# An already tuned kernel for one block (S5, pooling, short convolution, mixture of experts): order and operand places in the mixer's first part

### Which function is being tuned?

```python
def s5_mixer(u, lam_re, lam_im, b_re, b_im, c_re, c_im, d_skip, log_step, w_glu, b_glu):
    ...
    step = jnp.exp(log_step.astype(f32))[:, None]
    mag = jnp.exp(lr * step)
    ar = mag * jnp.cos(li * step)
    ai = mag * jnp.sin(li * step)
    ...
    bbar_r = kr[..., None] * bre - ki[..., None] * bim
    bbar_i = kr[..., None] * bim + ki[..., None] * bre
    bu_r = jnp.einsum('blgh,gph->blgp', ug, bbar_r)
    bu_i = jnp.einsum('blgh,gph->blgp', ug, bbar_i)
    ...
    _, _, h_r, h_i = lax.associative_scan(_complex_linear_combine, (a_r, a_i, bu_r, bu_i), axis=1)
    y = (jnp.einsum('blgp,ghp->blgh', h_r, c_re.astype(f32))
         - jnp.einsum('blgp,ghp->blgh', h_i, c_im.astype(f32)))
    y = y.reshape(bsz, L, SSM_WIDTH) + d_skip.astype(f32) * uf
    z = jax.nn.gelu(y)
    out = z * jax.nn.sigmoid(z @ w_glu.astype(f32) + b_glu.astype(f32))
    return out.astype(u.dtype)

def reference(x, norm_mix, w_in, ...):
        hn = rmsnorm(x, norm_mix[l])
        proj = hn @ w_in[l]
        u, p, bg, cg, hv = jnp.split(proj, splits, axis=-1)
        y_ssm, y_pool, y_conv = s5_mixer(u, ...), pool_mixer(p, ...), short_conv_mixer(bg, cg, hv, ...)
        ...
        x = x + mixed @ w_out[l]
        x = x + moe_ffn(rmsnorm(x, norm_ffn[l]), ...)
    return rmsnorm(x, final_norm)
```

### What does the change do?

- First loads: x and the u part of `w_in` come in three parts (k 0 to 1, 2 to 3, 4 to 7) instead of two, the state parameters needed first (`ld_lam`) ahead of the rest, and ScalarE runs a Square on a constant ahead of its first real work.
- The sum of squares of x: eight accumulating matmuls with `ones` on TensorE instead of three GpSimd additions and one matmul. The scale `rcq` is reduced before its square root instead of after it.
- Input matrices: `bbar` and the temporary `t4` are in PSUM, and the work is done in four quarters per part of 512 elements, each with its own signal, with the scale factors' work between the quarters. GpSimd builds `hc` with a subtraction and `pw_neg` instead of negated copies of C; its temporary is in `xn`.
- TensorE: projection 1 comes after three of the eight transposes, and projections 2, 3 and 4 after V; K, V and the transposes come without projections between them. ScalarE's and GpSimd's orders follow.
- The scan reads the coefficients `a8` from PSUM.

```diff
-        tmp_p = at(acc, 0, 1024)
-        bbar = [at(acc, 1024 + 256 * i, 256) for i in range(2)]
-        c_pos = [at(prm, S_CR + 256 * i, 256) for i in range(2)]
-        c_neg = [at(acc, 1536 + 256 * i, 256) for i in range(2)]
+        bbar = [ps[:, 3, 256 * i:256 * i + 256] for i in range(2)]
+        c_ri = [at(prm, S_CR + 256 * i, 256) for i in range(2)]
+        hc_tmp = at(xn, 1024, 1024)
...
+        k_split = ((0, 2), (2, 4), (4, 8))
+        front = [None, None]
...
-            for n, (src, k) in enumerate(front):
-                if n < 2:
-                    sync.dma_start(at(xn, 1024 * n, 1024), x_t[:, 1024 * n:1024 * n + 1024]).then_inc(s.ld_xt[n], 16)
+            for m, (k0, k1) in enumerate(k_split):
+                sync.dma_start(at(xn, TOK * k0, TOK * (k1 - k0)), x_t[:, TOK * k0:TOK * k1]).then_inc(s.ld_xt[m], 16)
+                sync.dma_start(r3(at(ring, 512 * k0, 512 * (k1 - k0)), k1 - k0),
+                               w_in_k[:, k0:k1, 0:512]).then_inc(s.ld_wu[m], 16)
+            for n in range(2, FRONT_LOADS):
+                src, k = front[n]
...
             tt = nc.gpsimd.tensor_tensor
 
 
-            pool.wait_ge(s.sq_x, 2)
-            link(tt(sqx[:, 0:4], sqx[:, 0:4], sqx[:, 4:8], ALU.add))
-            link(tt(sqx[:, 0:2], sqx[:, 0:2], sqx[:, 2:4], ALU.add))
-            tt(sqx[:, 0], sqx[:, 0], sqx[:, 1], ALU.add).then_inc(s.sq_sum, 1)
-
-
+            pool.wait_ge(s.ld_cs, 16)
+            pool.wait_ge(s.sq_x, 3)
             pool.wait_ge(s.pow_ready, 1)
-            pool.wait_ge(s.ld_cs, 16)
-            pool.wait_ge(s.ss_x, 1)
-            n8 = 8
-
...
-            for g0 in (0, n8):
-                t3 = tmp_p.rearrange("p (g j h) -> p g j h", g=n8, j=L8)
-                for part, (a, b) in enumerate(((c_pos[0], c_neg[1]), (c_neg[0], c_neg[1]))):
-                    o = hc[part].rearrange("p (g j h) -> p g j h", g=NP, j=L8)[:, g0:g0 + n8]
-                    tt(o, of_c(a, g0), of_pow(part, g0), ALU.mult)
-                    link(tt(t3, of_c(b, g0), of_pow(1 - part, g0), ALU.mult))
-                    last = tt(o, o, t3, ALU.add)
...
+
+            def build_hc(g0, part):
+                t3 = hc_tmp.rearrange("p (g j h) -> p g j h", g=8, j=L8)
+                pr, pi = pw[:, 0, 1:9, g0:g0 + 8], (pw[:, 1, 1:9, g0:g0 + 8], pw_neg[:, :, g0:g0 + 8])[part]
+
+                def of_pow(a):
+                    return a.rearrange("p j g -> p g j").unsqueeze(3).to_broadcast([P, 8, L8, H])
+
+                def of_c(c):
+                    return r3(c, NP)[:, g0:g0 + 8, :].unsqueeze(2).to_broadcast([P, 8, L8, H])
+                o = hc[part].rearrange("p (g j h) -> p g j h", g=NP, j=L8)[:, g0:g0 + 8]
+                tt(o, of_c(c_ri[0]), of_pow((pr, pi)[part]), ALU.mult)
+                link(tt(t3, of_c(c_ri[1]), of_pow((pi, pr)[part]), ALU.mult))
+                return tt(o, o, t3, ALU.subtract)
+            for g0 in (0, 8):
+                for part in range(2):
+                    link(build_hc(g0, part))
             pool.wait_ge(s.gbt_full, 8)
             pool.wait_ge(s.k_full, 1)
             nc.gpsimd.memset(at(arena, 2048, 4096), 0.0).then_inc(s.toep_zero, 1)
+            pool.wait_ge(s.v_full, 2)
+            nc.gpsimd.memset(acc[:, :], 0.0).then_inc(s.sz_zero, 1)
 
 
             pool.wait_ge(s.ld_cst, 16)
...
         def _(act):
             link = linker(act, s.act_step)
             A = nc.scalar.activation
+            act.dma_start(prm[:, 0:S_BR], ssm[:, 0:S_BR]).then_inc(s.ld_lam, 16)
             act.dma_start(col[:, 0:V_RB], cols[:, 0:V_RB]).then_inc(s.ld_vec, 16)
-            act.dma_start(prm[:, 0:S_CR], ssm[:, 0:S_CR]).then_inc(s.ld_ssm, 16)
-
-            for i in range(2):
-                act.wait_ge(s.ld_xt[i], 16)
-                if i == 0:
+            act.dma_start(prm[:, S_BR:S_CR], ssm[:, S_BR:S_CR]).then_inc(s.ld_ssm, 16)
+            act.wait_ge(s.eps_ready, 1)
+            A(ff_sd, epsc, ACT.Square)
+
+            for m, (k0, k1) in enumerate(k_split):
+                act.wait_ge(s.ld_xt[m], 16)
+                if m == 0:
                     act.wait_ge(s.ld_vec, 16)
-                for k in range(4 * i, 4 * i + 4):
+                for k in range(k0, k1):
                     A(xg[:, k, :], xt[:, k, :], ACT.Copy, scale=at(col, V_NM + k, 1)).then_inc(s.xg_ready, 1)
-                A(sqx[:, 4 * i:4 * i + 4, :], xt[:, 4 * i:4 * i + 4, :], ACT.Square).then_inc(s.sq_x, 1)
+                A(sqx[:, k0:k1, :], xt[:, k0:k1, :], ACT.Square).then_inc(s.sq_x, 1)
             act.wait_ge(s.angle, 1)
             A(trig_sc, trig_sc, ACT.Sin).then_inc(s.trig, 1)
             act.wait_ge(s.ss_x, 1)
-            act.wait_ge(s.eps_ready, 1)
             A(rb_x[:, :], ps[:, 6, 0:TOK], ACT.Sqrt, bias=epsc[:, 0:1], scale=1.0 / D).then_inc(s.sd_x, 1)
+            act.wait_ge(s.ssq_ready, 1)
+            A(sdq, rcq, ACT.Sqrt, bias=epsc[:, 0:1], scale=1.0 / D).then_inc(s.sdq_ready, 1)
 
 
             act.wait_ge(s.unit_used, 1)
...
+            act.wait_ge(s.ut_full, 1)
+            A(bdn[:, :], ps[:, 6:8, :], ACT.Copy).then_inc(s.u_ready, 1)
...
+            act.wait_ge(s.v_full, 1)
+            A(vbuf[:, 64:].rearrange("p (c r g) -> p r g c", c=NC, r=2)[:, 0], v_src(0), ACT.Copy).then_inc(s.v_out, 1)
+
             act.wait_ge(s.pads, 1)
             act.wait_ge(s.proj_full, 1)
             for k in range(2):
...
-            dve.wait_ge(s.ld_ssm, 16)
+            dve.wait_ge(s.ld_lam, 16)
...
-            dve.wait_ge(s.sq_sum, 1)
-            dve.wait_ge(s.ld_cs, 16)
-            TS(at(acc, 1536, 512), at(prm, S_CR, 512), -1.0, None, ALU.mult)
-            TS(at(prm, S_KI, 512), at(prm, S_KI, 512), -1.0, None, ALU.mult)
+            dve.wait_ge(s.ld_ssm, 16)
...
-
-            dve.wait_ge(s.sd_x, 1)
             dve.wait_ge(s.ld_cst, 16)
-            picked = r3(at(arena, 14336, 256), L8)
-            link(TT(picked, r3(rb_x[:, :], L8), diag32.unsqueeze(1).to_broadcast([P, L8, NC]), ALU.mult))
-            link(v.tensor_reduce(rcq, picked, AX_X, ALU.add))
-            v.reciprocal(rcq, rcq).then_inc(s.rcq_ready, 1)
-            dve.wait_ge(s.rcq_ready, 1)
-
-
-            for g0 in (0, 8):
-                t4 = spf.rearrange("p (g t h) -> p g t h", g=8, t=L8)
+            TT(dsk, at(col, V_DS, 4).unsqueeze(2).to_broadcast([P, 4, H]),
+               diag16.unsqueeze(1).to_broadcast([P, 4, H]), ALU.mult)
+            dve.wait_ge(s.ld_cs, 16)
+            TS(at(prm, S_KI, 512), at(prm, S_KI, 512), -1.0, None, ALU.mult)
+            TS(pw_neg, pw[:, 1, 1:9, :], -1.0, None, ALU.mult).then_inc(s.pow_ready, 1)
+            dve.wait_ge(s.pow_ready, 1)
+
+            def scaled_sum():
+                dve.wait_ge(s.sd_x, 1)
+                picked = r3(at(arena, 14336, 256), L8)
+                link(TT(picked, r3(ps[:, 6, 0:TOK], L8), diag32.unsqueeze(1).to_broadcast([P, L8, NC]), ALU.mult))
+                v.tensor_reduce(rcq, picked, AX_X, ALU.add).then_inc(s.ssq_ready, 1)
+
+            def scaled_root():
+                dve.wait_ge(s.sdq_ready, 1)
+                v.reciprocal(rcq, sdq).then_inc(s.rcq_ready, 1)
+
+            def gbt_out(n):
+                dve.wait_ge(s.gbt_full, 2 * n + 2)
+                v.tensor_copy(gbt[:, 4 * n:4 * n + 4, :, 1, :],
+                              ps[:, (1, 7)[n % 2], :].rearrange("p (g e s) -> p g e s", g=4, e=2)).then_inc(s.gbt_dve, 1)
+
+            def build_gb(n):
+                g0 = 4 * n
+                t4 = ps[:, 5, :].rearrange("p (g t h) -> p g t h", g=4, t=L8)
 
                 def of_pow(r):
-                    return pw[:, r, 0:8, g0:g0 + 8].rearrange("p t g -> p g t").unsqueeze(3).to_broadcast([P, 8, L8, H])
+                    return pw[:, r, 0:8, g0:g0 + 4].rearrange("p t g -> p g t").unsqueeze(3).to_broadcast([P, 4, L8, H])
 
                 def of_b(r):
-                    return bb[r][:, g0:g0 + 8, :].unsqueeze(2).to_broadcast([P, 8, L8, H])
+                    return bb[r][:, g0:g0 + 4, :].unsqueeze(2).to_broadcast([P, 4, L8, H])
                 for r in range(2):
-                    o = gb[r].rearrange("p (g t h) -> p g t h", g=NP, t=L8)[:, g0:g0 + 8]
+                    o = gb[r].rearrange("p (g t h) -> p g t h", g=NP, t=L8)[:, g0:g0 + 4]
                     TT(o, of_b(0), of_pow(r), ALU.mult)
                     link(TT(t4, of_b(1), of_pow(1 - r), ALU.mult))
-                    last = TT(o, o, t4, ALU.add if r else ALU.subtract)
-                    if (g0, r) == (8, 1):
-                        last.then_inc(s.gb_ready, 1)
-                        dve.wait_ge(s.gb_ready, 1)
-                    else:
-                        link(last)
-
-
+                    TT(o, o, t4, ALU.add if r else ALU.subtract).then_inc(s.gb_ready, 1)
+                    dve.wait_ge(s.gb_ready, 2 * n + r + 1)
+
+            build_gb(0)
+            scaled_sum()
+            build_gb(1)
+            scaled_root()
+            build_gb(2)
+            build_gb(3)
             dve.wait_ge(s.xg_ready, NK)
```

(141 more changed lines are left out.)

### Where does the old version spend its time?

One profiled execution on the slowest core, in us unless ns is written; L12 is line 12 of the kernel. 1 busy time (PEld: TensorE's weight loads), 2 busy tenths in 40 slices (PEclk: granted clock), 3 DMA queues, 4 the chain that ended last, 5 costly groups with the idle time before them and its releaser, 6 DMA issues.

```text
span 1083.5 us, 13409 instructions
## 1 busy us (share of the span) xinstructions
PE 982.3 (91%) x5490; PEld 407.2 (38%) x5490; DVE 304.3 (28%) x581; ACT 118.0 (11%) x202; POOL 61.2 (6%) x40
## 2 busy tenths in 40 slices
PE   7568999999999999899998989898989999898986
PEld 6455653434343433242323323242323232332323
DVE  6959541222222212021222211221202122211123
ACT  3023520000000000000000000000000000000002
POOL 2953100000000000000000000000000000000000
PEclk9879999999999999999999999999999999999999
DMA  9607459999999999999999999999999999999994
GB/s 352 263 1 273 168 235 415 429 428 428 428 429 429 428 429 428 429 427 429 428 428 429 428 429 428 428 429 428 428 429 428 428 428 429 428 428 429 428 428 168
DMA packets 34231, 422.05 MB, mean 390 GB/s; under 512 B 3744, under 2 KB 3744, under 8 KB 9504
## 3 DMA queue, kind: packets, MB, share of 16 engines
q1 hardware_dynamic: 32704, 417.88, 91.2%
q0 software_dynamic: 512, 2.36, 0.6%
q10 hardware_dynamic: 992, 1.49, 0.5%
HBM read 419.48 MB, written 1.05 MB: 388 GB/s over the span
## 4 chain that ended last, share of the span: by engine, by line
PE 54%; DMA 35%; DVE 10%; issue 1%; DVEq 0%; ACT 0%; SPq 0%; ACTq 0%
DMA ring<-w_dn 35%; PE ps L1347 18%; PE ps L1367 17%; PE ps L1334 6%; PE ps L1420 5%; PE ps L1380 2%; PE ps L1116 1%; DVE arena L814 1%; DVE arena L1021 1%; DVE arena L854 1%; DVE arena L815 1%; DVE arena L816 1%; DVE arena L856 1%; PE ps L1128 1%; PE ps L1262 1%
## 5 line engine op out<-in xcount | busy, mean ns | idle before, releaser
L1347 PE MATMUL ps<-ring,arena 128*64 128x512 f32 x1536 | 342.6, 596 | 20.8 <-DMA ring<-w_gu 20.8
L1347 PEld LDWEIGHTS ps<-ring,arena 128*64 128x64 f32 x1536 | 105.1, 137 | 235.7 <-issue 199.8
L1367 PE MATMUL ps<-ring,arena 128*64 128x512 f32 x768 | 175.4, 598 | 10.5 <-DMA ring<-w_dn 10.5
L1026 DVE TENSOR_SCALAR arena<-ps 128x512 f32<-128x512 f32 x32 | 22.1, 692 | 465.0 <-PE ps L1347 465.0
L1347 PE MATMUL ps<-arena 128*64 128x512 f32 x512 | 115.9, 594 | 14.9 <-DMA arena<-w_gu 14.9
L1367 PEld LDWEIGHTS ps<-ring,arena 128*64 128x64 f32 x768 | 52.1, 136 | 110.8 <-issue 92.1
L1021 DVE COPY arena<-ps 64x512 f32<-64x512 f32 x32 | 22.2, 694 | 193.1 <-PE ps L1367 193.1
L1420 PE MATMUL ps<-arena 128*128 128x512 f32 x128 | 59.1, 605 | 14.0 <-DVE arena L1021 14.0
L1347 PEld LDWEIGHTS ps<-arena 128*64 128x64 f32 x512 | 35.7, 137 | 91.7 <-issue 66.2
L1334 PEld LDWEIGHTS ps<-arena,xn 128*128 128x128 f32 x544 | 62.0, 192 | 13.4 <-issue 13.4
L1334 PE MATMUL ps<-arena,xn 128*128 128x128 f32 x544 | 65.2, 278 | 0.0
(11 more groups left out here) (254 smaller groups left out, 561.9 us busy)
## 6 DMA issues: line engine op xcount, KB each, us to landing
ring<-w_gu SPq DMA_DIRECT2D x96, 2048.0 KB, 35.2
ring<-w_dn SPq DMA_DIRECT2D x48, 2048.0 KB, 30.0
arena<-w_gu SPq DMA_DIRECT2D x32, 2048.0 KB, 34.3
arena<-w_dn SPq DMA_DIRECT2D x16, 2048.0 KB, 34.4
ring<-w_in SPq DMA_DIRECT2D x6, 1024.0 KB, 16.8
ring<-w_out SPq DMA_DIRECT2D x4, 1024.0 KB, 17.8
xn<-x_t SPq DMA_DIRECT2D x2, 512.0 KB, 6.8
ring<-w_glu SPq DMA_DIRECT2D x1, 1024.0 KB, 18.1
```

Of the source, the lines that this page charges most:

```text
L1026: TS(gsb, ps[:, 2 + 2 * i, :], LIMIT, None, ALU.min).then_inc(s.g_ready, 1)
L1347: last = mm(ps[64 * h:64 * h + 64, 2 + 2 * e + b, :], xtg[:, k, 64 * e:64 * e + 64], r3(slot(n), 2)[:, k % 2, FE * b + 512 * h:FE * b + 51 ...
L1367: last = mm(ps[64 * h:64 * h + 64, Y_BANK[e], :], act_t[e][:, (kf % 4) * P + (kf // 4) * 64:(kf % 4) * P + (kf // 4) * 64 + 64], r3(slot(n ...
```

### How fast was the old version?

| | before |
|---|---|
| median of 3 runs | 1086.72 us (1085.89 to 1086.82) |
| the profiled execution | 1085.82 us, span 1083.5 us |
| PE busy | 982.3 us (91%) |
| DVE, ACT, POOL busy | 304.3, 118.0, 61.2 us |
| DMA | 422.05 MB, mean 390 GB/s |
| chain that ended last | PE 54%, DMA 35%, DVE 10% |

### Did it help?

Run time went down by 2.7%.

The changed kernel takes 1057.75 us (1057.52 to 1058.1, 4 runs) against 1086.71 us: a ratio of 0.973, with a 95% interval of 0.9718 to 0.9741, or 29.0 us less. The profiled execution took 1057.53 us (span 1055.6 us), that of before 1085.82 us (1083.5 us).

The account below looks back on a forecast made before the run. The prediction took a chain of dependent work in the mixer as the bound, before a DMA-bound expert stream. The scan's start 30 us earlier, less 6 us given back on TensorE, made 24 us: 1063 us, range 1056 to 1070 us.

Parts of the forecast that it names:

- The builds: VectorE building input matrices in the mixer: 24 halves at 0.69 us, 16.5 us, from near 23.5 to near 41.5 us.
- The scan: Mixer scan: starts near 52 us instead of 82.7 us, 30 us earlier, with two projections of 3.6 us off its path.
- TensorE behind it: Projections 2 to 7 run beside the scan; TensorE reaches the state products near 81.5 us, giving back 6 of 30 us.
- The other side: PSUM operands wait for GpSimd as SBUF ones do: builds take 44 us, scan starts near 78 us, kernel 1089 us.

Follow-up runs that it names:

- the front: Changed kernel with x and w_in loads in halves, state parameters in one load, no early Square, sums of squares by GpSimd: 1059.87 us.

### Why was the prediction right?

**The main cause.** Of the 29.0 us, 20.3 us hang on one thing: VectorE no longer stands still beside GpSimd while it builds the input matrices, since each of its instructions there has an operand in PSUM. With only `bbar` and the temporary put back in SBUF the kernel took 1078.09 us instead of 1057.75 us. A build of 512 elements then took 1.9 to 2.7 us while GpSimd ran and 0.68 us after it had ended, against 0.69 us throughout with an operand in PSUM. The 20.3 us are the worth of PSUM in the new order: with SBUF operands the 24 halves took 38.6 us, more than the old kernel's twelve whole builds (32.6 us), since each of GpSimd's twelve instructions held up one of them, and PSUM brings them to 17.3 us.

The Trainium skill has this in "SBUF — State Buffer", section "SBUF: two separate sides": a GpSimd instruction and a VectorE instruction with two SBUF inputs (or in a two-port mode) share a port pair, the one that starts first holds it for its whole length, and the other is blocked. The trace agrees: a half build that began at 28.77 us, 0.5 us after a GpSimd instruction of 2.69 us, took 2.73 us and ended 0.5 us after it. The same page of the Trainium skill, "Who interferes with whom", says that a VectorE instruction with at most one SBUF input, outside the two-port modes, does not contend. The trace agrees here too, with 0.69 us for such a half beside GpSimd instructions of 2.0 to 2.4 us.

**Where the gain is on the path.** TensorE's ledger up to the state products: the u projection ends at 29.4 instead of 33.1 us (3.7 us), idle time after it falls from 24.0 to 2.6 us (21.4 us), the work in between is 1.8 us shorter, and the state products take 3.70 instead of 4.89 us (1.2 us). That is 28.1 us, and the span is 27.9 us shorter. The expert stage is the same before and after.

**The builds** were put at 24 x 0.69 = 16.5 us, to run from 23.5 to 41.5 us. They ran from 23.3 to 40.5 us. What carried this was one row of the old trace, in which VectorE read a PSUM operand beside a busy GpSimd at full speed. The old builds beside GpSimd were read as "3.0 us and more"; they took 2.57 to 3.27 us, and no term of the sum hangs on that. The start, 7.7 us earlier, was given to earlier loads and the sums taken from GpSimd. With both undone (and ScalarE's early Square) it was 27.1 us, so that is 3.9 us of it. The rest lies just ahead of the builds in the old trace: two operations on 16 elements met GpSimd's first output matrix, which the prediction did not name, and took 2.0 us each instead of 0.17 us, and the scale factors took 1.1 us there. Together that is 4.8 us, of which other small work moved to this place takes 0.7 us back. These two were not undone by themselves.

**The scan** was to start near 52 us; it started at 50.6 us, 32 us earlier than before. **TensorE behind it** was to give 6 of 30 us back, as projections leave the way to the scan but not the engine. It gave back 5.2 of 32 us (79.13 instead of 105.97 us at the state products). With two projections, 7.2 us of work, put back in front of the scan, the kernel took 1061.46 us, 3.7 us more and not 7.2. In the execution that was traced, 1.8 us slower than the change's, the scan still had its results ready before TensorE came for them; what held TensorE up was a wait of 2.4 us for GpSimd's pooling work, which starts behind the same point. So in that execution nothing of the loss was the scan's. The other three were 2.1 to 2.3 us slower than it and have no trace, so their remainder stays open.

**What was mis-sized: 5 us.** The prediction said 24 us and 1063 us. TensorE reached the state products 2.4 us earlier than the 81.5 us of the sum: the builds ended 1.0 us earlier, the way from there to the scan took 10.1 us (10.5 us in the sum), and TensorE's stretch from the scan's start to the state products 28.5 us (29.5 us in the sum). Rounding 24.5 us to 24 us is 0.5 us. The state products themselves had no term and took 1.2 us less. The last 0.9 us lie behind them or in the executions: the traced ones differ by 28.3 us, the medians by 29.0 us.

The 1.2 us are the clock's. In the old kernel these products follow a wait of 5.0 us and ran at a granted clock of 0.75 of full speed, 2.4 GHz, that is for a part of the time at the lower level of 1.2 GHz; in the changed kernel nothing is waited for, and it was 1.00. The same shows at the builds' gap of the old kernel, with TensorE idle from 44.7 to 63.6 us: from 44.8 to 63.6 us the granted clock was 0.56 and from 63 to 68 us, where the transposes ran, 0.55. Those two places make most of the 3.0 us of shorter busy time.

The end of the u projection was not in the sum either. In the changed kernel TensorE comes to the last input matrix at 40.5 us, just as VectorE finishes it, after one wait of 1.7 us. Had the projection ended 3.7 us later, as before, TensorE would have come some 2 us later (an estimate, 3.7 less 1.7 us). With loads, parameters and sums as before, the kernel took 1059.87 us, 2.1 us more than the change, but there the builds came 3.9 us later as well.

**The other side**, in which PSUM operands wait for GpSimd just the same (1089 us), did not come: no build beside GpSimd took longer than 0.69 us.

**What is left open.** Undone one at a time, the operands (20.3 us), two projections (3.7 us) and the front (2.1 us) make 26.1 of the 29.0 us. The quarters, projection 1's new place, the early signals and the scan's coefficients in PSUM were not undone by themselves. The scan ended at 69.4 us, the last copy of its result (on ScalarE, behind other work) at 75.8 us, and TensorE needed them at 79.1 us, so the scan's own gain (its longest step 0.28 us now, 1.06 us before) cannot have counted.

### What carries over to other kernels?

When an engine waits for VectorE work that runs beside GpSimd, compare one instruction's time with and without a busy GpSimd in the same trace; if they differ, try an operand in PSUM for the VectorE instruction before moving work about. Then count the bound engine's whole load to the next join: work taken off the way to a wait comes back as load on that engine, and what can be won is its idle time and the time at a low clock. A reordering must be followed on every engine that starts behind the moved point, GpSimd too: here GpSimd's pooling work ended 0.7 us before TensorE needed it, where the scan could have ended over 7 us later (69.4 us, a copy of 2.0 us, needed at 79.1 us).

### What did the runs show of the hardware?

- Held-up engines took turns: with SBUF operands, GpSimd's twelve instructions held up twelve of the 24 half builds, whose 0.69 us became 1.9 to 2.7 us, and GpSimd's own multiplications went from 2.02 us to 2.34 to 2.47 us. The wait shows as busy time of the instruction, not as idle time before it.
- A small VectorE instruction is held up as long as a large one: with the front put back, one of 16 elements, 0.17 us elsewhere, took 2.31 us beside a GpSimd addition of 2.36 us. It has a single tensor input, in SBUF, so in this case it is not only instructions with two SBUF inputs that wait.
- An idle time of 2.4 us in TensorE was followed by a granted clock of 0.77 over 7.5 us in one kernel (SBUF operands and two projections put back; 0.50 from 90 to 93 us), and by 1.00 in another with the same wait (only the projections put back).
